# A 16-column projection turned around: its weights stationary in four column strips, strips added by two turning products

### Which function is being tuned?

```python
D_MODEL = 1024; SEQ = 256; GDN_HEADS = 8
proj = h @ w_in
u_pool, qkv, z, beta_in, a_in, gate_in = jnp.split(proj, IN_SPLITS, axis=-1)
...
beta = jnp.transpose(jax.nn.sigmoid(beta_in.astype(jnp.float32)), (0, 2, 1))
g = -jnp.exp(a_log.astype(jnp.float32)) * jax.nn.softplus(a_in.astype(jnp.float32) + dt_bias.astype(jnp.float32))
```

### What was edited?

The 16 columns of weights are now the stationary side. They are fetched twice, side by side, so that a chunk is 32 columns wide and fills a strip of 32 output partitions. Channel chunk 4r + j goes to strip j of bank 5, with all 256 tokens moving; each strip adds up two chunks. ScalarE copies the four strips to on-chip memory ahead of its last Silu. Behind the two pool pairs, two products with a strip tile of 128 tokens stationary and a constant 128x16 table (one where the partition modulo 32 equals the column) add the strips and turn the result to tokens on partitions, in the same place in bank 4 as before. A new wait for the tables stands before it. A number of semaphores are merged so that two new ones fit: one semaphore that counts further takes the place of several, with the thresholds shifted to match, and the order of work at those places is as before (one such place is shown).

```diff
-        wba = work[:, 8704:8832].rearrange("p (c n) -> p c n", c=KC)
+        wba = work[:, 8704:8960].rearrange("p (c n) -> p c n", c=KC)
         rows = work[:, 8832:8960]
         conv_rows = work[:, 8960:9088]
+        ba_strips = work[:, 8960:9216]
...
+    put("sixteen", r[:, :16] % 32 == q[:, :16])
...
-            pool.dma_start(wba, cut(w_in, COL_BA, 2 * HEADS)).then_inc(early_in, 16)
+            for i in range(2):
+                pool.dma_start(wba[:, :, 16 * i:16 * i + 16], cut(w_in, COL_BA, 2 * HEADS)).then_inc(early_in, 16)
...
             for i in range(12):
+                if i == 11:
+                    act.wait_ge(pe_bastrips, 1)
+                    nc.scalar.activation(ba_strips, bank[5][:, 0:S], ACT.Copy).then_inc(act_bastrips, 1)
                 act.wait_ge(vec_conv, i + 1)
                 a = qkv[:, 2 * i:2 * i + 2, :]
                 nc.scalar.activation(a, a, ACT.Silu).then_inc(act_silu, 1)
...
-            pe.wait_ge(early_in, 16 * 6)
-            for t in range(T):
-                for k in range(KC):
-                    mm = nc.tensor.matmul(bank[4][:, t * 16:(t + 1) * 16], hT[:, k, t * P:(t + 1) * P], wba[:, k, :],
-                                          start=(k == 0), stop=(k == KC - 1))
-            mm.then_inc(pe_ba, 1)
+            pe.wait_ge(early_in, 16 * 7)
+            pe.wait_ge(tables_in, 16)
+            for r in range(2):
+                for j in range(4):
+                    k = 4 * r + j
+                    mm = nc.tensor.matmul(bank[5][32 * j:32 * j + 32, 0:S],
+                                          wba[:, k, :], hT[:, k, :],
+                                          start=(r == 0), stop=(r == 1))
+            mm.then_inc(pe_bastrips, 1)
             arrived(chunk_no["pool"][0])
             for i in range(2):
                 pair_of(12 + i, chunk_no["pool"][0], 2 * i, hT)
+            pe.wait_ge(act_bastrips, 1)
+            for t in range(T):
+                mm = nc.tensor.matmul(bank[4][:, t * 16:(t + 1) * 16], ba_strips[:, t * P:(t + 1) * P],
+                                      const_tile("sixteen"), start=True, stop=True)
+            mm.then_inc(pe_ba, 1)
             free_slot(chunk_no["pool"][0])
             ada2_columns(5)
...
-                    act.wait_ge(pe_gt1, i + 1)
+                    act.wait_ge(pe_spread, i + 2)
...
-                    spread(mod[:, 16:24], i, 6).then_inc(pe_gt1, 1)
+                    spread(mod[:, 16:24], i, 6).then_inc(pe_spread, 1)
```

More of the change, by code:

```diff
@@ L70 @@
                   ("off32T", P), ("off64T", P), ("iota", S + 1), ("row", 1),
-                  ("pick", 63), ("qscale", 1), ("count", len(WINDOWS) * 16), ("expert", E)):
+                  ("pick", 63), ("qscale", 1), ("count", len(WINDOWS) * 16), ("expert", E), ("sixteen", 2 * HEADS)):
     CONST[_name] = (_at, _w)
@@ L283, in program @@
         act_xsq = sem("act_xsq")
-        act_xrms = sem("act_xrms")
         vec_xn = sem("vec_xn")
@@ L295, in program @@
         act_silu = sem("act_silu")
+        pe_bastrips = sem("pe_bastrips")
+        act_bastrips = sem("act_bastrips")
         pe_ba = sem("pe_ba")
@@ L350, in program @@
         vec_mod2 = sem("vec_mod2")
-        pe_rbias = sem("pe_rbias")
         vec_rbias = sem("vec_rbias")
-        pe_gt1 = sem("pe_gt1")
         act_gt1 = sem("act_gt1")
@@ L374, in program @@
         vec_mask = sem("vec_mask")
-        pe_rank = sem("pe_rank")
+        pe_route = sem("pe_route")
         vec_route = sem("vec_route")
@@ L397, in program @@
         vec_gatew0 = sem("vec_gatew0")
-        pe_gatewT = sem("pe_gatewT")
-        pe_gt2 = sem("pe_gt2")
         act_gt2 = sem("act_gt2")
         vec_b2 = sem("vec_b2")
-        vec_counts = sem("vec_counts")
-        pe_ends = sem("pe_ends")
         vec_blocks = sem("vec_blocks")
-        pe_blocks = sem("pe_blocks")
         act_fin = sem("act_fin")
@@ L573, in _ @@
             nc.scalar.activation(stat[:, 0, 2:4], stat[:, 0, 0:2], ACT.Sqrt, scale=1.0 / D,
-                                 bias=small[:, 16:17]).then_inc(act_xrms, 1)
+                                 bias=small[:, 16:17]).then_inc(act_xsq, 1)
             act.wait_ge(used[3], 1)
@@ L672, in _ @@
             for i, row in enumerate((scale_row, shift_row)):
-                act.wait_ge(pe_spread, i + 1)
+                act.wait_ge(pe_spread, i + 4)
                 for h in range(2):
@@ L704, in _ @@
             root(1)
-            act.wait_ge(pe_gt2, 1)
+            act.wait_ge(pe_spread, 6)
             nc.scalar.activation(gt2_row, bank[6][:, :], ACT.Copy).then_inc(act_gt2, 1)
@@ L992, in _ @@
                                               start=(k == 0), stop=(k == KC - 1))
-                    mm.then_inc(pe_rbias, 1)
+                    mm.then_inc(pe_spread, 1)
                 for t in range(T):
@@ L1165, in _ @@
                         carry(mm)
-            mm.then_inc(pe_gt2, 1)
+            mm.then_inc(pe_spread, 1)
             turn_x1(3)
@@ L1177, in _ @@
                     mm = nc.tensor.matmul(bank[5][:, t * E:(t + 1) * E], ones, mask[:, 0, :], start=False, stop=True)
-            mm.then_inc(pe_rank, 1)
+            mm.then_inc(pe_route, 1)
             pe.wait_ge(act_gt2, 1)
@@ L1298, in _ @@
             gather(0)
-            pe.wait_ge(vec_counts, 1)
+            pe.wait_ge(vec_blocks, 1)
             nc.tensor.matmul(bank[6][:, 32:32 + E], blocks_row, const_tile("causal")[0:E, 0:E],
-                             start=True, stop=True).then_inc(pe_ends, 1)
+                             start=True, stop=True).then_inc(pe_route, 1)
             turn_x(0)
@@ L1305, in _ @@
             w1_chunk(0, 0)
-            pe.wait_ge(vec_blocks, 1)
+            pe.wait_ge(vec_blocks, 2)
             for i in range(2):
                 mm = nc.tensor.transpose(bank[6][0:1, 64 + i * P:64 + (i + 1) * P], block_cols[:, i:i + 1], ident)
-            mm.then_inc(pe_blocks, 1)
+            mm.then_inc(pe_route, 1)
             w1_chunk(0, 1)
@@ L1313, in _ @@
                 mm = nc.tensor.transpose(bank[2][:, t * P:(t + 1) * P], gatew_twice[:, t, :], ident)
-            mm.then_inc(pe_gatewT, 1)
+            mm.then_inc(pe_route, 1)
             w1_chunk(0, 2)
@@ L1338, in _ @@
             nc.vector.memset(small[:, 16:17], EPS).then_inc(vec_eps, 1)
-            dve.wait_ge(act_xrms, 1)
+            dve.wait_ge(act_xsq, 3)
             link(recip(stat[:, 0, 2:4], stat[:, 0, 2:4]))
@@ L1400, in _ @@
             dve.wait_ge(pe_ba, 1)
-            dve.wait_ge(early_in, 16 * 6)
+            dve.wait_ge(early_in, 16 * 7)
             tt(heads_in[:, APLUS], bank[4][:, 0:32].rearrange("p (t n) -> p t n", t=T)[:, :, 8:16],
@@ L1543, in _ @@
                 if g == 0:
-                    dve.wait_ge(pe_rbias, 1)
+                    dve.wait_ge(pe_spread, 1)
                     tt(rb[:, :], rb[:, :], bank[6][:, 0:E], ALU.add)
@@ L1656, in mark @@
                     .then_inc(vec_onehot, 1)
-            dve.wait_ge(pe_rank, 1)
+            dve.wait_ge(pe_route, 1)
             dve.wait_ge(vec_mask, 2)
@@ L1662, in _ @@
             mark(0)
-            dve.wait_ge(pe_rank, 2)
+            dve.wait_ge(pe_route, 2)
             link(ts(counts_e[:, 0:1], bank[6][0:E, 0:1], float(SLOTS), 1.0, ALU.is_gt, ALU.add))
@@ L1668, in _ @@
                 link(tt(counts_e[:, 0:1], counts_e[:, 0:1], counts_e[:, 1:2], ALU.add))
-            ts(blocks_row, ones[0:E, :], counts_e[:, 0:1], None, ALU.mult).then_inc(vec_counts, 1)
-            dve.wait_ge(pe_ends, 1)
+            ts(blocks_row, ones[0:E, :], counts_e[:, 0:1], None, ALU.mult).then_inc(vec_blocks, 1)
+            dve.wait_ge(pe_route, 3)
             row = const_tile("row")
@@ L1692, in _ @@
             copy(gatew_twice[:, :, SLOTS:SLOTS + E], gatew).then_inc(vec_gatew, 1)
-            dve.wait_ge(pe_blocks, 1)
+            dve.wait_ge(pe_route, 4)
             copy(blocks_i[:, 2 * P:2 * P + E], bank[6][0:1, 32:32 + E])
@@ L1702, in _ @@
             ins.then_inc(vec_b2, 1)
-            dve.wait_ge(pe_gatewT, 1)
+            dve.wait_ge(pe_route, 5)
             copy(gatewT, bank[2][:, 0:S]).then_inc(vec_b2, 1)
```

### What did one profiled run look like?

One profiled execution on the slowest core, in us unless ns is written; L12 is line 12 of the kernel. 1 busy time (PEld: TensorE's weight loads), 2 busy tenths in 40 slices (PEclk: granted clock), 3 DMA queues, 4 the chain that ended last, 5 costly groups with the idle time before them and its releaser, 6 DMA issues.

```text
span 1384.9 us, 17303 instructions
## 1 busy us (share of the span) xinstructions
PE 1288.4 (93%) x6461; PEld 621.9 (45%) x6462; DVE 392.9 (28%) x987; ACT 184.7 (13%) x394; POOL 56.9 (4%) x51
## 2 busy tenths in 40 slices
PE   4999989999999999999899999999999999999996
PEld 1888868889843333333233332333333332333322
DVE  1698446642243112111121111121121111121112
ACT  2000113322121001100001000010011000010002
POOL 0210004321000000000000000000000000000000
PEclk8999999999998999999999999999999999999999
DMA  9997550006445999999999999699999999999994
GB/s 375 370 331 274 182 183 1 1 1 246 156 164 224 425 425 427 427 427 426 425 425 428 428 425 428 252 429 425 425 426 429 425 428 426 424 427 428 425 428 201
DMA packets 65493, 471.60 MB, mean 341 GB/s; under 512 B 3981, under 2 KB 4298, under 8 KB 31674
## 3 DMA queue, kind: packets, MB, share of 16 engines
q1 hardware_dynamic: 64672, 469.61, 82.2%
q10 hardware_dynamic: 538, 1.13, 0.2%
q0 software_dynamic: 256, 0.48, 0.2%
HBM read 470.16 MB, written 1.05 MB: 340 GB/s over the span
## 4 chain that ended last, share of the span: by engine, by line
PE 51%; DMA 42%; DVE 3%; SPq 2%; issue 1%; ACT 1%; POOL 0%; DVEq 0%
DMA ring<-in_exp_w_dram 41%; PE bank L1219 17%; PE bank L771 13%; PE bank L1245 6%; PE bank L1119 2%; PE bank L1190 2%; DMA ring<-in_w_in_dram 2%; PE bank L1257 1%; SPq L481 1%; PE bank L1211 1%; PE bank L926 1%; PE bank L1041 1%; PE bank L1025 1%; PE bank L1038 1%; PE bank L816 0%
## 5 line engine op out<-in xcount | busy, mean ns | idle before, releaser
L1219 PE MATMUL bank<-ring,work 128*64 128x512 f32 x2112 | 472.3, 598 | 49.0 <-DMA ring<-in_exp_w_dram 49.0
L1219 PEld LDWEIGHTS bank<-ring,work 128*64 128x64 f32 x2112 | 144.9, 137 | 373.6 <-issue 273.7
L1245 PE MATMUL bank<-ring,work 128*64 128x512 f32 x1056 | 233.9, 595 | 0.0
L771 PE MATMUL bank<-region_h,ring 128*128 128x256 f32 x704 | 158.0, 386 | 2.3 <-DVE region_h L1373 1.2
L771 PEld LDWEIGHTS bank<-region_h,ring 128*128 128x128 f32 x704 | 135.3, 194 | 21.3 <-DMA ring<-in_w_in_dram 2.8
L1245 PEld LDWEIGHTS bank<-ring,work 128*64 128x64 f32 x1056 | 73.0, 137 | 137.3 <-issue 137.3
L728 ACT ACTIVATE work<-work 128x256 f32<-128x256 f32 x66 | 27.6, 418 | 766.3 <-DVE work L1710 766.3
L1710 DVE TENSOR_SCALAR work<-bank 128x256 f32<-128x256 f32 x66 | 27.6, 419 | 347.7 <-PE bank L1219 347.7
L1737 DVE TENSOR_TENSOR work<-bank,work 128x512 f32<-128x512 f32 x33 | 22.8, 692 | 315.6 <-PE bank L1245 315.6
L1190 PE MATMUL bank<-qkv,work 128*64 128x512 f32 x272 | 65.9, 606 | 0.6 <-DVE work L1650 0.6
L1257 PE MATMUL bank<-work 64*128 64x512 f32 x264 | 65.6, 615 | 0.8 <-DVE work L1737 0.8
(11 more groups left out here) (295 smaller groups left out, 897.3 us busy)
## 6 DMA issues: line engine op xcount, KB each, us to landing
ring<-in_exp_w_dram SPq DMA_DIRECT2D x192, 2048.0 KB, 23.7
ring<-in_w_in_dram SPq DMA_DIRECT2D x13, 2048.0 KB, 13.5
ring<-in_ada_w_dram SPq DMA_DIRECT2D x12, 2048.0 KB, 13.8
ring<-in_w_gdn_out_dram SPq DMA_DIRECT2D x2, 2048.0 KB, 10.0
ring<-in_w_out_dram SPq DMA_DIRECT2D x2, 2048.0 KB, 15.3
ring<-in_w_pool_out_dram SPq DMA_DIRECT2D x1, 2048.0 KB, 7.9
region_x<-in_x_dram SPq DMA_DIRECT2D x2, 512.0 KB, 4.0
region_x<-in_x_dram ACTq DMA_DIRECT2D x2, 512.0 KB, 5.2
```

What stands on the lines that cost most here:

```text
L771: mm = nc.tensor.matmul(out_ap, w(k) if w else w_slot(n, j, k), rhs[:, k, :], start=(k == 0), stop=(k == kc - 1))
L1219: mm = nc.tensor.matmul(bank[b][h * SLOTS:(h + 1) * SLOTS, :], xT[:, c % 4, c // 4, :], slot_as(q, 2)[:, i, lo:lo + 512], start=False, sto ...
L1245: mm = nc.tensor.matmul(bank[2][o * SLOTS:(o + 1) * SLOTS, :], actT[:, b, c, h, :], slot_as(4 + b, 2)[:, h, lo:lo + 512], start=(b + h + c ...
```

### What were the times without the change?

| what | value |
|---|---|
| time, median of 3 runs | 1385.56 us (1385.4 to 1387.38) |
| the profiled execution's own time | 1386.72 us |
| its span in the profile | 1384.9 us |
| granted TensorE clock, mean | 0.984 |
| TensorE busy | 1288.4 us (93%) |

### What was expected?

The prediction took TensorE as the bound where the change acts: 5.26 + 1.63 - 1.0 - 0.45 = 5.4 us saved, less 0.6 us for the second fetch, gives 4.8 us. It forecast 1380.8 us, range 1379.2 to 1383.4 us.

### Faster or slower?

About level: a run takes 0.30% less time than it did.

| | kernel before | kernel after |
|---|---|---|
| time, median | 1385.95 us (19 runs, 1382.88 to 1390.99) | 1381.19 us (19 runs, 1376.38 to 1389.76) |
| the profiled execution's own time | 1386.72 us | 1383.45 us |
| its span | 1384.9 us | 1381.5 us |

The ratio is 0.9970, 95% interval 0.9961 to 0.9980: faster by 4.8 us at the medians, 3.3 us between the two profiled executions and 3.4 us between their spans.

The account below looks back on a forecast made before the run.

Parts of the forecast that it names:

- TensorE as the bound: From 60 us to 174 us the chain of waits stays on TensorE without a gap, the 5.26 us small projection on it.
- The sum on TensorE: On TensorE's path, if the clock no longer falls: 5.26 + 1.63 - 1.0 - 0.45 = 5.4 us saved.
- the slow clock behind the small products: First two pairs after the small projection took 15.55 us, the next two 13.92: 1.63 us of slow clock to be saved.
- The split of that sum: Small projection's 5.26 us counted as work paced by weight loads; slow clock counted only as 1.63 us in the pairs behind.
- The fetch of the weights twice: Early, while TensorE waits for its second chunk of weights: fetching the 16 columns twice gives back an estimated 0.6 us.
- the rest moves along: VectorE, transfers around it, route and expert stream should move along with TensorE's marks; the stream's length stays.
- The total: Whole kernel: 5.4 - 0.6 = 4.8 us saved, predicted time 1380.8 us, chance 0.85 of being faster.
- The other side: Strip or turning products drop the clock to 1.2 GHz through the pool pairs: 13.92 us becomes nearly 28, about 1391 us.

### Why was the prediction right, and where a term of it was mis-sized?

**The main cause: the clock of TensorE, and second to it less work on the path that TensorE bounds.** The kernel took 1381.19 us after 1385.95. In the profiled execution of the kernel before, the 32 instructions of the small projection and the pool pairs behind them ran for 6.8 us at 1.2 GHz instead of 2.4, which lost 3.4 us; in that of the kernel after the clock stays at 1.00 there. With the old products kept, only cut into four pieces of 8 instructions and moved between earlier pairs, the kernel took 1381.72 us (ratio to before 0.9976, interval 0.9958 to 0.9995); their 32 instructions took 3.20 us in place of 5.26, and the clock stayed at 1.00 behind each. So most of the gain needs no rewriting of the products. Why the clock falls at the old place, the length of the run or the 8 conditioning instructions with one moving column just before it, the runs do not separate; the place alone is not enough, since products of 256 columns there, 3.57 us of them in one strip, left it at 1.00. Over all executions the mean granted clock was 0.9847 for the kernel before and 0.9878 for the kernel after. A straight line through 49 executions of the kernel before gives 1.08 us for each 0.001 of mean clock, so 0.0031 is some 3.3 us. Of the 5.36 us that TensorE's path loses between 124 and 146 us, 3.4 us are clock and 1.9 us are work; 1.46 us are given back earlier, where the second chunk of weights came later.

**TensorE as the bound, right.** The forecast held that from 60 us to 174 us every microsecond saved on TensorE moves the rest, because the chain of waits never leaves it there. In the trace after, that chain is again on TensorE without a gap.

**The sum on TensorE, right: 5.4 us forecast, 5.36 us measured.** The new products in four strips were forecast at 1.0 us and took 1.00; the two products that add the strips and turn the result: 0.45 forecast, 0.35 found and 0.09 more in the conditioning products behind them; the slow clock behind the small products 1.63 forecast, 15.55 - 14.01 = 1.54 found. Pricing new products from groups of the same shape in the same trace worked to a tenth of a microsecond. That the old products had a pace set by the weight loads and not by the columns agrees with the rows at full clock: 8 instructions with one moving column take 0.79 us, 8 with 16 columns 0.80 us.

**The split of that sum, mis-sized.** The forecast took the 5.26 us of the old 16-column products as work whose pace the weight loads set and gave the clock only the 1.63 us behind it. At full clock the same 32 instructions took 3.20 us in four pieces, 3.48 and 3.58 us in one. Some 1.8 us inside the 5.26 were slow clock too. So the clock's share of the 5.36 us is 3.4 us and the work's 1.9 us, where the forecast had 1.6 and 3.8. The granted clock of 0.67 over the 5.4 us of that stretch stood in the profile before; it should have been multiplied out: 5.4 us x 0.33 = 1.8 us. The error did not reach the forecast time, since both shares go away together. Who reads it that way also sees a cheaper change to try, moving the old products in pieces between earlier pairs.

**What the strips add.** With all eight products in one strip the kernel took 1384.04 us and the products 3.57 us; in four strips they take 1.00 us. The Trainium skill, page "TensorEngine Tiling (Array Packing)", section Key Properties, says that different tiles can load weights and multiply in parallel, and the table in its section Theoretical Speedup gives up to 4x for a dimension of 32 or less. This case agrees: 3.57 / 1.00 is 3.6.

**The fetch of the weights twice, right in kind, unsettled in size.** 0.6 us was forecast for fetching the 16 columns twice. Ten microseconds with the transfer engines full moved 310 to 314 GB/s with two fetches and 328 to 339 with one, worth 0.5 us; the awaited chunk landed 1.46 us later in the profiled execution, but landings with one fetch alone spread over 2.6 us. With the second fetch replaced by a copy on the chip the kernel took 1382.76 us, no gain that can be seen, and the kernel before with a second fetch added took 1387.88 us, with an interval of the ratio of 0.9990 to 1.0027. Its price in the time is not known to better than about 2 us. The forecast had worked its 0.6 us out from about 370 GB/s beside the small loads. That is the mean of the slice of 34.6 us that holds this very stretch; from 45 to 50 us the kernel before moved 385 GB/s, so by the same working its small loads together cost 1.5 us and not 1.1.

**That the rest moves along, nearly.** The forecast let the route and the stream of experts follow with their length unchanged. Of 3.9 us at 180 us the profiled execution has 3.2 us left when the tokens of the first experts are gathered (418.05 us before, 414.81 after) and 3.4 us at the end. The way to there from the second last group of output projection products (8 instructions) took 18.1 us before and 18.8 us after, and 18.2 to 19.3 us in the six experiments, four of which have the old products. So it varies by more than was lost, and nothing in the change is seen to make it longer.

**The total, closer than its terms.** The forecast was 4.8 us and the medians differ by 4.8 us. But the profiled executions differ by 3.9 us at the sum of squares and by 3.4 us at the end, the kernel before had medians of 1385.49 to 1385.95 us in three groups, and the price of the second fetch is open by more than 1 us. That the median came out at the forecast to within half a microsecond is in part luck.

**The other side, a dip of the clock through the pool pairs at 1391 us, did not come.** Nor does that time follow from the forecast's own terms: a pair of pairs of 13.92 us at half the clock adds 13.9 us to 1380.8, which is 1394.7 us. Neither strips nor turning products lowered the clock, in four strips or in one. The strip products moved 256 columns for each weight load where the old form moved 16; the turning products move 16 too, but there are only 4 instructions of them, 0.35 us.

### What carries over to other kernels?

Read the granted clock beside every long run of products with few moving columns, and multiply it out before pricing the run: engine busy at 1.00 and clock at 0.67 means that a third of that time isn't work. Breaking such a run up and moving the pieces between earlier dense products gave nearly all that the rewrite gave (1381.7 and 1381.9 us against 1381.2 us), with no new buffer, table or semaphore. Moving it forward in one piece gave 1384.0 us, which these runs can tell neither from the pieces nor from the kernel before; look at the clock in the trace wherever it is put. Where the small side is 32 columns or fewer, four strips took 1.00 us where one took 3.57, but against the old form at full clock, here some 3.4 us, the strips with their turning products (1.00 + 0.35 + 0.09 = 1.44 us) save 2 us: look whether that is worth having.

### What did the runs show of the hardware that was not expected?

The clock fell while TensorE was busy without a gap. The granted clock went from 1.00 to 0.50 at about 125.8 us, 1.6 us into the run of 16-column products, in one trace; in another of the same order of work it went down at about 129.4 us, 3.5 us into it and at its end; in a third, with the run at 72 us, not at all. The Trainium skill, page "TensorE: Matmul & The Clock Gate", section Part 1, puts it that "the default state is throttled, and activity releases the throttle", names 1.2 and 2.4 GHz as the two states, and calls the number of products that run slowly at a kernel's start run-variable. This case agrees on the two levels, 0.50 and 1.00 in the rows, and shows a moment that varies too, of the fall and not of the release; here the fall came with TensorE busy 1.00 of the time before it.

Between executions of one kernel the time follows the clock: the kernel after took 1376.38 us at a mean clock of 0.991 and 1389.76 us at 0.982; over 49 executions of the kernel before the correlation is -0.93. So much of the spread of this kernel goes with how long its clock is down, and a difference of 1 to 2 us can't be told from ten executions.
